# Both halves of a group's decay products behind one weight unit, in a fused state-space, attention and feed-forward layer

### What is the reference?

```python
def mamba2_branch(z, xbc, dt_raw, conv_w, conv_b, dt_bias, a_log, d_skip, norm_w):
    ...
    y = ssd_chunked(xs, dt, A, Bm, Cm)
    y = y + d_skip.astype(jnp.float32).reshape(G, R)[..., None] * xs.astype(jnp.float32)
    y = y.reshape(b, s, SSM_D_INNER) * jax.nn.silu(z.astype(jnp.float32))
    y = y.reshape(b, s, G, SSM_D_INNER // G)
    y = y * lax.rsqrt(jnp.mean(y * y, axis=-1, keepdims=True) + SUBLN_EPS)
    y = y.reshape(b, s, SSM_D_INNER) * norm_w.astype(jnp.float32)
    return y.astype(z.dtype)
```

### Which lines change?

In `tail_between`, the second half of a group's products of `decay` and `xdt`, with the product of `cb` and `xdt_end` that follows it, is issued behind unit 2 together with the first half, and no longer behind unit 3. No instruction is added or removed, on any engine; unit 3 of that chunk runs behind the products.

```diff
             def tail_between(g):
                 def between(u):
-                    if u in (2, 3):
-                        y_products(g, u - 2)
+                    if u == 2:
+                        y_products(g, 0)
+                        y_products(g, 1)
                 return between
```

### What did one profiled run look like?

One profiled execution on the slowest core, in us unless ns is written; L12 is line 12 of the kernel. 1 busy time (PEld: TensorE's weight loads), 2 busy tenths in 40 slices (PEclk: granted clock), 3 DMA queues, 4 the chain that ended last, 5 costly groups with the idle time before them and its releaser, 6 DMA issues.

```text
span 2054.8 us, 27952 instructions
## 1 busy us (share of the span) xinstructions
PE 2046.9 (100%) x9530; PEld 1688.1 (82%) x9530; DVE 1565.0 (76%) x1860; ACT 1164.2 (57%) x1488; POOL 170.3 (8%) x195
## 2 busy tenths in 40 slices
PE   9999999999999999999999999999999999999999
PEld 8888877778888888888888888888888888887887
DVE  6777866665866777777767887898898889877866
ACT  5444655555556666666655454566666666645543
POOL 1121000000011222222100000000000000000000
PEclk9999999999999999999999999999999999999999
DMA  7656675554566665555565657598888888666574
GB/s 250 198 180 205 194 215 165 173 168 144 183 204 184 184 184 184 184 184 184 165 193 184 211 169 246 174 306 246 258 253 239 251 257 250 198 202 229 180 240 153
DMA packets 220627, 419.80 MB, mean 204 GB/s; under 512 B 16450, under 2 KB 22003, under 8 KB 220291
## 3 DMA queue, kind: packets, MB, share of 16 engines
q1 hardware_dynamic: 212162, 399.48, 61.1%
q0 software_dynamic: 7776, 18.94, 4.3%
q10 hardware_dynamic: 608, 0.34, 0.1%
HBM read 410.25 MB, written 4.26 MB: 202 GB/s over the span
## 4 chain that ended last, share of the span: by engine, by line
PE 97%; DVE 2%; DMA 1%; ACT 0%; issue 0%; SPq 0%; DVEq 0%; ACTq 0%
PE acc L2233 75%; PE side L2320 9%; PE acc L2320 6%; PE side L2249 3%; PE side L2534 1%; DVE w_lo L2025 1%; PE side L2389 1%; DMA w_raw<-in_w_ffn_down 1%; DVE w_raw L1940 0%; DMA x_row<-in_x 0%; PE side L2540 0%; PE acc L2249 0%; PE side L2463 0%; ACT w_hi L1205 0%; PE side L2404 0%
## 5 line engine op out<-in xcount | busy, mean ns | idle before, releaser
L1246 DVE TENSOR_TENSOR w_lo<-w_raw,w_hi 128x1024 fp32r<-128x1024 f32 x332 | 418.9, 1277 | 250.1 <-ACT w_hi L722 248.9
L722 ACT ACTIVATE w_hi<-w_raw 128x1024 fp32r<-128x1024 f32 x332 | 347.9, 1057 | 373.1 <-PE acc L2233 319.4
L2233 PE MATMUL acc<-w_hi,h_hi 128*128 128x512 f32 x1248 | 498.4, 399 | 0.2
L2233 PE MATMUL acc<-w_hi,h_lo 128*128 128x512 f32 x1248 | 487.2, 390 | 0.0
L2233 PE MATMUL acc<-w_lo,h_hi 128*128 128x512 f32 x1248 | 486.0, 389 | 0.0
L2233 PEld LDWEIGHTS acc<-w_hi,h_hi 128*128 128x128 f32 x1248 | 234.4, 188 | 51.0 <-issue 5.6
L2233 PEld LDWEIGHTS acc<-w_hi,h_lo 128*128 128x128 f32 x1248 | 234.2, 188 | 50.4
L2233 PEld LDWEIGHTS acc<-w_lo,h_hi 128*128 128x128 f32 x1248 | 234.7, 188 | 47.9 <-issue 1.9
L1919 DVE TENSOR_TENSOR w_lo<-w_raw,w_hi 128x1024 fp32r<-128x1024 f32 x136 | 165.3, 1222 | 38.0 <-ACT w_hi L1126 35.4
L1042 ACT ACTIVATE w_hi<-w_raw 128x1024 fp32r<-128x1024 f32 x110 | 116.4, 1060 | 116.1 <-PE acc L2233 71.5
L1126 ACT ACTIVATE w_hi<-w_raw 128x1024 fp32r<-128x1024 f32 x136 | 142.9, 1057 | 66.4 <-PE acc L2233 50.9
(11 more groups left out here) (434 smaller groups left out, 3458.6 us busy)
## 6 DMA issues: line engine op xcount, KB each, us to landing
w_raw<-in_w_in SPq DMA_DIRECT2D x320, 512.0 KB, 4.3
w_raw<-in_w_ffn_down SPq DMA_DIRECT2D x88, 512.0 KB, 4.9
w_raw<-in_w_ffn_gate SPq DMA_DIRECT2D x68, 512.0 KB, 4.5
w_raw<-in_w_ffn_up SPq DMA_DIRECT2D x68, 512.0 KB, 5.3
w_raw<-in_w_ssm_proj SPq DMA_DIRECT2D x64, 512.0 KB, 4.4
side_raw<-in_w_ffn_up SPq DMA_DIRECT2D x40, 512.0 KB, 4.6
w_raw<-in_w_attn_proj SPq DMA_DIRECT2D x32, 512.0 KB, 3.7
w_raw<-in_w_out SPq DMA_DIRECT2D x32, 512.0 KB, 4.8
```

What stands on the lines that cost most here:

```text
L722: nc.scalar.activation(w_hi[:, r], w_raw[:, n % RING], ACT.Copy).then_inc(hi_ready, 1)
L1246: nc.vector.tensor_tensor(w_lo[:, r], w_raw[:, n % RING], w_hi[:, r].bitcast(F32), ALU.subtract).then_inc(lo_ready, 1)
L2233: done = nc.tensor.matmul(acc[p][:, t], a[:, k0 + kk, cut], w[:, r, kk], start=first and kk == n == 0, stop=last and kk == UK - 1 and n == ...
```

### How long did it take before?

| | |
|---|---|
| time, median of 3 runs | 2057.44 us (2055.44 to 2057.53) |
| the profiled execution's own time, and its span | 2056.46 us, 2054.8 us |
| TensorE matmul busy | 2046.9 us (100%) |
| VectorE busy | 1565.0 us (76%) |
| ScalarE busy | 1164.2 us (57%) |
| chain that ended last | PE 97%, DVE 2%, DMA 1% |
| granted TensorE clock | full in all slices |
| the 256 decay products (L2534), first to last | 647.4 to 1013.8 us |
| waits of TensorE for the scaled rows (L1611) in that stage | 0.3 us, once, in the first group |

### What happened to the run time?

About level: a run takes 0.38% more time than it did.

| | before | after |
|---|---|---|
| time, median | 2056.91 us (6 runs, 2055.44 to 2059.42) | 2064.52 us (6 runs, 2063.0 to 2068.57) |
| span of the profiled execution | 2054.8 us | 2061.4 us |
| ratio of the times | | 1.0038, 95% interval 1.0028 to 1.0048 |

The change made the kernel 7.6 us slower, 0.38%. The whole difference lies in the stage of the state-space groups: the first decay product starts at 647.6 us before and 647.7 us after, and the transposes of the last group's rows start at 1028.57 us before and at 1035.25 us after, that is 6.6 us more between the same two points, as much as the spans differ.

A forecast was written before the change was run, and what follows sets the result against it. The prediction took TensorE to bound the stage. Six groups' waits, 3.6 to 5.4 us, with 0.7 us saved on switches gave plus 2.9 to 4.7 us net: 2060.8 us predicted, between 2055.8 and 2065.

The forecast's parts named there:

- TensorE bounds the stage, so its waits are the loss: Stage of the state-space groups: TensorE is busy for 100% of the span, at the full granted clock.
- Unit 3 ends later, the load of unit 7 no longer decides when it is rounded, and the gating behind its split moves: Unit 3 ends about 2 us later, ScalarE rounds unit 7 near 757.7 us, not 755.72; VectorE's gating moves about 1.8 us.
- The masks hold the scaling: VectorE's scaling of a group's rows, 3.02 us for two instructions, ended just after GpSimd's masks, as if held by them.
- The slack is 0.9 us: Before the change, VectorE's scaling ended at 772.2 us and TensorE took the rows at 773.09, leaving 0.9 us.
- The shift is 1.5 to 1.8 us, so a group loses 0.6 to 0.9 us: Scaled rows come 1.5 to 1.8 us later, so TensorE waits 0.6 to 0.9 us for them.
- Six groups lose; the slack of the first is used up already: First group, with its later load, and last group, without masks, left out; six groups lose 3.6 to 5.4 us.
- One switch fewer saves 0.09 us a group, 0.7 us in all: TensorE switches once less from small products to a unit's matmuls: 0.09 us for each of 8 groups, 0.7 us.
- the two failed terms: The count of six losing groups, 3.6 to 5.4 us, and the 0.7 us saved by one switch fewer a group.
- The greater chance, 0.58: Whole kernel: time within 0.2% of before, 0.58; slower by over 0.2% had 0.38, faster by over 0.2% 0.04.
- The way in which nothing would wait: VectorE and ScalarE catch up within the slack, or scaling slips between the masks; only 0.7 us is left, 2056.7 us.

### Why the prediction named the right mechanism and undersized it

The main cause: weight units stream through a ring of four slots, so unit 7 needs the slot of unit 3. With the second half of the products ahead of unit 3, that unit frees its slot 2.6 us later against the products, and ScalarE rounds unit 7 2.4 us later. The gating of the group's rows stands behind the split of unit 7 on VectorE; so the gating, the squares, the root and GpSimd's masks (its additions to the next group's decay exponents) move 2.1 us back. The masks then hold VectorE, first a split and then the row scaling behind it, so that the rows are ready 1.8 us later than before, against a slack of 0.9 us, and TensorE, which has hardly another wait in this stage, waits 1.0 us for the scaled rows in each of seven groups: 7.2 us in all, 0.3 us before. Either of two edits that leave the products where the change put them takes the whole loss away: with the masks held back until the rows were scaled the kernel took 2057.13 us, with the gating ahead of the split 2056.55 us, beside 2056.34 us for the kernel before and 2064.52 us for the change.

Point by point:

- **TensorE bounds the stage, so its waits are the loss.** Right. The stage became 6.6 us longer, its wait for the rows 6.9 us.
- **Unit 3 ends later, the load of unit 7 no longer decides when it is rounded, and the gating behind its split moves.** Right. ScalarE waited for loads of units 29.1 us before and 0.2 us after. With both halves behind unit 3 the load decided again and the time was 2057.58 us; with the halves behind units 1 and 2, not in a row, it was 2064.72 us, beside 2056.34 us for the kernel before. So the place of the second half against unit 3 decides, and not that the products stand in a row.
- **The masks hold the scaling.** The forecast read this from the end times of the masks and of the scaling, and said "as if"; it was right. Two scalings of 128 x 512 took 3.00 us beside the masks and 0.88 us once the masks were put behind them. In the last group, which has no masks beside it, they took 0.88 us before and after the change. The rule fits the Trainium skill, "SBUF — State Buffer", section "Who interferes with whom": VectorE and GpSimd share a pair of ports under an exclusive lock, taken among others by `tensor_scalar` in a two-port mode and, where the GpSimd instruction reads SBUF, by a VectorE instruction with two SBUF inputs. The traces agree in that instructions of both kinds were held: besides the scalings, the splits (two SBUF inputs) took 3.3 us on average beside the masks when these were put behind the scaled rows, and 1.2 us alone. That the ports are the reason, no run here shows.
- **The slack is 0.9 us.** Right: rows ready at 21.5 us behind the products' start, wanted at 22.4 us.
- **The shift is 1.5 to 1.8 us, so a group loses 0.6 to 0.9 us.** Slightly low. Unit 3 was taken to end 2 us later, for a second half and last product of 2.24 us. It ended 2.6 us later: the unit's first step now stands behind the last product and is 0.64 us, where it was 0.32 us. The masks moved 2.1 us and the rows 1.8 us, and a group lost 1.0 us by the weight loads, 0.8 us by the matmuls.
- **Six groups lose; the slack of the first is used up already.** This step failed. A group without slack loses the whole of its shift. The first group's chain moved less than the 2.1 us of a later group, as its load of unit 7 had come later before, but it moved: its masks went from 663.1 to 663.8 us with its products all but in place (647.6 and 647.7 us), and its wait grew from 0.3 to 1.0 us. That is 0.7 us left out of the sum.
- **One switch fewer saves 0.09 us a group, 0.7 us in all.** This step failed too. One longer first step (0.32 us in place of 0.23) was taken for a cost that goes with the switch. The whole sequence is 4.03 us before and 4.02 us after: 32 products in a row take 3.51 us to the next instruction, two runs of 16 take 1.70 and 1.72 us, 0.09 us less together, which is what the longer first step adds.

With the two failed terms put right and 1.0 us a group, the forecast of plus 2.9 to 4.7 us becomes plus 6 x 1.0 + 0.7 = 6.7 us; the spans differ by 6.6 us and the medians by 7.6, with 4 to 6 us between the shortest and the longest execution of each kernel. The forecast time, 2060.8 us, was 3.7 us too low. It lies inside the range because the range, up to 2065 us, was wider than the sum, which reached only 2062.1 us (4.7 us over the 2057.44 us measured before). The greater chance, 0.58, was on a difference within 0.2%, where the measured one is 0.38%. The way in which nothing would wait, 2056.7 us, did not come about. ScalarE and VectorE had no time to catch up before the masks started, because the masks themselves are at the end of the chain that was late. Nor did the scaling slip in between the two masks: a split of 1.2 us stood ahead of it there, got through behind the first mask (3.43 us with the hold), and the first scaling was held by the second mask (2.60 us in place of 0.48).

### What carries over to other kernels?

Where engines run a fixed number of units ahead, moving work of TensorE across a unit moves the moment when that unit's buffer comes free, and with it everything that stands behind the use of that buffer in the other engines' order. Follow the moved instant through those queues to the next place where TensorE waits, and compare it with the slack there, in the groups that have least of it too. A small result that is early is worth nothing if the instruction that consumes it stands behind one that became late; here the products' sum was there in time, and putting the gating ahead of the late split took the loss away (2056.55 us in place of 2064.52).

### What did the runs show of the hardware?

When VectorE had splits or scalings queued and GpSimd its masks, they took turns at each instruction's end. In the kernel with the masks put behind the scaled rows, where two masks met two splits, the splits took 3.2 and 3.4 us (1.2 alone) and the masks 2.4 and 3.4 us. By these records, of which GpSimd's are rough, a mask ended at 772.2 us, a split at 773.3, a mask at 775.6 and a split at 776.6: by its length, each but the first was held until the one before it in this order had ended. So one VectorE instruction got through between two masks and the next was held again, which is why in the changed kernel a scaling of 0.48 us could take 2.60 us right behind a split that had just been let through.

The cost of a switch on TensorE from products of 64 columns back to matmuls of 512 columns can't be read from the first step alone. That step was 0.09 us longer, but two runs of 16 products were 0.09 us shorter together than 32 in a row.
